# A mixture-of-experts gather handed on in two halves, with the rank products regrouped

**Profile.** One profiled execution on the slowest core, in us unless ns is written; L12 is line 12 of the kernel. 1 busy time (PEld: TensorE's weight loads), 2 busy tenths in 40 slices (PEclk: granted clock), 3 DMA queues, 4 the chain that ended last, 5 costly groups with the idle time before them and its releaser, 6 DMA issues.

```text
span 1827.9 us, 26401 instructions
## 1 busy us (share of the span) xinstructions
PE 1747.4 (96%) x10404; PEld 1524.0 (83%) x10404; DVE 1521.3 (83%) x1285; ACT 1219.8 (67%) x949; POOL 127.2 (7%) x140
## 2 busy tenths in 40 slices
PE   8999999999999999999999999999999999999997
PEld 7977899999899999988877877778777787778775
DVE  5787656679555676677999999999999999999997
ACT  5455444443333345445788888889888898888985
POOL 1255000000000000431000000000000000000000
PEclk9999999999999999999999999999999999999998
DMA  7521345554354555326799999999999999999994
GB/s 284 191 94 70 138 173 190 202 240 161 110 202 172 189 214 198 125 87 250 308 428 427 428 428 428 428 429 428 429 428 428 429 428 429 428 428 428 429 428 171
DMA packets 40645, 544.13 MB, mean 298 GB/s; under 512 B 4624, under 2 KB 4752, under 8 KB 5904
## 3 DMA queue, kind: packets, MB, share of 16 engines
q1 hardware_dynamic: 40592, 543.39, 72.4%
HBM read 542.33 MB, written 1.05 MB: 297 GB/s over the span
## 4 chain that ended last, share of the span: by engine, by line
PE 60%; DMA 15%; issue 6%; ACT 5%; DVE 4%; POOL 0%; DVEq 0%; ACTq 0%; POOLq 0%; SPq 0%
PE psum L1412 18%; DMA ring<-in_w 15%; PE psum L987 12%; PE psum L837 7%; PE psum L997 6%; PE psum L1426 4%; ACT arena_r L1823 3%; PE psum L1441 2%; PE psum L880 2%; DVE ring_r L2340 1%; PE psum L1176 1%; PE psum L897 1%; PE psum L1350 1%; PE psum L1314 1%; PE psum L848 1%
## 5 line engine op out<-in xcount | busy, mean ns | idle before, releaser
L2340 DVE TENSOR_TENSOR ring_r<-ring,arena_r 128x4096 fp32r<-128x4096 f32 x192 | 847.4, 4422 | 15.4 <-ACT arena_r L1823 11.7
L1823 ACT ACTIVATE arena_r<-ring 128x4096 fp32r<-128x4096 f32 x188 | 682.5, 3630 | 63.9 <-DMA ring<-in_w 63.3
L1412 PE MATMUL psum<-arena_r,stream_r 128*128 128x512 f32 x1024 | 410.5, 401 | 11.0 <-DVE stream_r L2429 9.4
L1412 PE MATMUL psum<-ring_r,stream_r 128*128 128x512 f32 x1024 | 402.9, 393 | 0.0
L1412 PEld LDWEIGHTS psum<-arena_r,stream_r 128*128 128x128 f32 x1024 | 194.8, 190 | 55.6 <-DVE ring_r L2340 11.5
L1610 ACT ACTIVATE arena_r<-ring 128x3072 fp32r<-128x3072 f32 x40 | 111.0, 2774 | 187.5 <-DMA ring<-in_ffn 187.5
L1412 PEld LDWEIGHTS psum<-ring_r,stream_r 128*128 128x128 f32 x1024 | 194.7, 190 | 39.0
L987 PE MATMUL psum<-arena_r 128*128 128x256 f32 x672 | 190.2, 283 | 0.0
L987 PE MATMUL psum<-stream_r,ring_r 128*128 128x256 f32 x672 | 190.2, 283 | 0.0
L987 PE MATMUL psum<-stream_r,arena_r 128*128 128x256 f32 x672 | 190.1, 283 | 0.0
L1441 PE MATMUL psum<-arena_r 128*128 128x512 f32 x512 | 161.2, 396 | 11.3 <-DVE arena_r L2488 10.4
(11 more groups left out here) (336 smaller groups left out, 2687.7 us busy)
## 6 DMA issues: line engine op xcount, KB each, us to landing
ring<-in_w SPq DMA_DIRECT2D x192, 2048.0 KB, 12.8
ring<-in_ffn SPq DMA_DIRECT2D x44, 1536.0 KB, 6.4
ring<-in_w_in SPq DMA_DIRECT2D x8, 2048.0 KB, 7.9
ring<-in_in_w SPq DMA_DIRECT2D x7, 2048.0 KB, 12.5
ring<-in_out_w SPq DMA_DIRECT2D x7, 2048.0 KB, 8.1
ring<-in_l_in SPq DMA_DIRECT2D x8, 1536.0 KB, 8.7
ring<-in_proj SPq DMA_DIRECT2D x2, 2048.0 KB, 8.2
ring<-in_misc SPq DMA_DIRECT2D x1, 1632.0 KB, 8.8
```

The costliest lines, as they stand in the source:

```text
L1412: last = mm(dst, xg[:, k, :], b[:, k * D_EXPERT:(k + 1) * D_EXPERT], start=(k == 0 and b is u_hi), stop=(k == KD - 1 and b is u_lo))
L1823: A(w_hi[u % HI_SLOTS], ring[:, MOE_SLOT[at], :], ACT.Copy).then_inc(m_hi, 1)
L2340: V.tensor_tensor(ring_r[MOE_SLOT[u % NM]][:, :], raw, w_hi[u % HI_SLOTS].bitcast(F32), ALU.subtract).then_inc(m_lo, 1)
```

**Old kernel.**

- time, median of 3 runs: 1828.56 us (1828.12 to 1831.13)
- the profiled execution: 1829.66 us, span 1827.9 us
- TensorE matmul busy: 1747.4 us (96%)
- TensorE weight load busy: 1524.0 us (83%)
- VectorE busy: 1521.3 us (83%)
- ScalarE busy: 1219.8 us (67%)
- GpSimd busy: 127.2 us (7%)
- DMA, whole span: 544.13 MB, mean 298 GB/s
- DMA, slices 21 to 39 of the page's 40: 427 to 429 GB/s each

**Computes.**

```python
def hier_moe(h, w_group, b_group, w_expert, b_expert, w1, w3, w2):
    g_prob = jax.nn.softmax((hf @ w_group) + b_group, axis=-1)
    g_w, g_idx = lax.top_k(g_prob, 1)
    e_logits = ((hf @ w_expert) + b_expert).reshape(T, N_GROUPS, EXPERTS_PER_GROUP)
    e_sel = e_logits[jnp.arange(T), g_idx[:, 0]]
    top_v, top_i = lax.top_k(e_sel, TOP_K)
    gate = (g_w * jax.nn.softmax(top_v, axis=-1)).reshape(-1)
    ...
    def expert_block(args):
        xb, e = args
        return (jax.nn.silu(xb @ w1[e]) * (xb @ w3[e])) @ w2[e]
    ...
    out = jnp.zeros((T + 1, D)).at[row_token].add(row_gate[:, None] * ys)
```

**Change tried.** The ranks come from two products in place of three (the triangle with both token tiles at once, and ones with the first tile added onto the second half). The products for the totals of the groups move behind the ranks, into a bank of their own, and their maximum moves behind the first selection. The first gather is written to two PSUM banks, four feature chunks each, with a semaphore for each half; VectorE writes the high and the low part of each half by itself, the first half between its two searches for a maximum. Unit 0 waits for each half ahead of its four chunks. The filling products go from 5 to 4 ahead of the gather, and the 3 behind it are left out.

```diff
--- before.py
+++ after.py
@@ -439,6 +439,7 @@
         r_sub, r_exp, r_gate, r_pass = sem("r_sub"), sem("r_exp"), sem("r_gate"), sem("r_pass")
         e_masked = sem("e_masked")
         x_rows, m_sel, m_xg, m_xg_hi, m_xg_lo = sem("x_rows"), sem("m_sel"), sem("m_xg"), sem("m_xg_hi"), sem("m_xg_lo")
+        first_half, first_high, r_totals = sem("first_half"), sem("first_high"), sem("r_totals")
         m_gate_mm, m_sel_turned, m_selT, m_gate = sem("m_gate_mm"), sem("m_sel_turned"), sem("m_selT"), sem("m_gate")
         m_hi, m_lo, m_unit, m_silu, m_h = sem("m_hi"), sem("m_lo"), sem("m_unit"), sem("m_silu"), sem("m_h")
         m_raw, m_fold, m_hT_hi, m_hT_lo = sem("m_raw"), sem("m_fold"), sem("m_hT_hi"), sem("m_hT_lo")
@@ -660,6 +661,7 @@
         NU = len(UNITS)
 
         H1_BANK, H3_BANK, Y_BANK, T_BANK, SMALL_BANK, XG_BANK, S_BANK = 0, 1, (4, 5), 6, 7, 3, (2, 3, 7, 4)
+        FIRST_BANK = Y_BANK[1]
 
         def hi_lo_passes(x_hi, x_lo, u_hi, u_lo):
 
@@ -1394,11 +1396,9 @@
             occupy(6)
             pe.wait_ge(r_gate, 1)
             begin("rank")
-            mm(bank("rank")[:, 0:8], strict, g_hot[:, 0, :], start=True, stop=True)
-            mm(bank("rank")[:, 8:16], ones, g_hot[:, 0, :], start=True, stop=False)
-            mm(bank("rank")[:, 8:16], strict, g_hot[:, 1, :], start=False, stop=True)
-            mm(bank("rank")[:, 16:24], ones, g_hot[:, 0, :], start=True, stop=False)
-            end("rank", mm(bank("rank")[:, 16:24], ones, g_hot[:, 1, :], start=False, stop=True))
+            mm(bank("rank")[:, 0:16].rearrange("p (a b) -> p a b", a=NT), strict, g_hot[:, :, :], start=True, stop=False,
+               skip_group_check=True)
+            end("rank", mm(bank("rank")[:, 8:16], ones, g_hot[:, 0, :], start=False, stop=True, skip_group_check=True))
             def expert_in(u, n):
 
                 kind, e = MOE[u]
@@ -1408,6 +1408,8 @@
                 dst = psum[:, H1_BANK if kind == "w1" else H3_BANK, :]
                 u_hi, u_lo = w_hi[u % HI_SLOTS], ring_r[MOE_SLOT[u]]
                 for k in range(KD):
+                    if u == 0 and k % 4 == 0:
+                        pe.wait_ge(m_xg_lo, n * 2 + (k // 4 + 1))
                     for b in (u_hi, u_lo):
                         last = mm(dst, xg[:, k, :], b[:, k * D_EXPERT:(k + 1) * D_EXPERT], start=(k == 0 and b is u_hi),
                                   stop=(k == KD - 1 and b is u_lo))
@@ -1443,14 +1445,18 @@
                                       stop=(e == PER_GROUP - 1 and j == NE - 1 and b is u_lo))
                 last.then_inc(m_unit, 1)
 
+            def gather_part(ks, bank_of):
+
+                for k in ks:
+                    for tc in range(NT):
+                        last = mm(psum[:, bank_of, k * CAP:(k + 1) * CAP], xn[:, tc, k * P:(k + 1) * P], sel_g[:, tc, 0:CAP],
+                                  start=(tc == 0), stop=(tc == NT - 1))
+                return last
+
             def gather(n):
 
                 pe.wait_ge(m_sel, n + 1)
-                for k in range(KD):
-                    for tc in range(NT):
-                        last = mm(psum[:, XG_BANK, k * CAP:(k + 1) * CAP], xn[:, tc, k * P:(k + 1) * P], sel_g[:, tc, 0:CAP],
-                                  start=(tc == 0), stop=(tc == NT - 1))
-                last.then_inc(m_xg, 1)
+                gather_part(range(KD), XG_BANK).then_inc(m_xg, 1)
 
             def gates_of(n):
                 for tc in range(NT):
@@ -1476,16 +1482,19 @@
                                   start=(part_y is y_hi), stop=(part_y is y_lo))
                     last.then_inc(m_sc, 1)
 
-            occupy(5)
+            for tc in range(NT):
+                last = mm(psum[:, SMALL_BANK, 0:8], ones, g_hot[:, tc, :], start=(tc == 0), stop=(tc == NT - 1))
+            last.then_inc(r_totals, 1)
+            occupy(4)
             pe.wait_ge(x_rows, NT)
-            gather(0)
+            pe.wait_ge(m_sel, 1)
+            gather_part(range(KD // 2), FIRST_BANK).then_inc(first_half, 1)
+            gather_part(range(KD // 2, KD), XG_BANK).then_inc(m_xg, 1)
             pe.wait_ge(r_pass, 1)
             passes = pe.value_load(passes_i[0:1, 0:1], min_val=1, max_val=T // CAP)
-            occupy(3)
             with pe.Fori(0, passes) as p:
                 with pe.Fori(0, N_GROUPS) as g:
                     n = pe.snap(p * N_GROUPS + g)
-                    pe.wait_ge(m_xg_lo, n + 1)
                     for u, (kind, e) in enumerate(MOE):
                         if kind == "w2":
                             expert_out(u, n)
@@ -2399,9 +2408,9 @@
             step(last)
 
             dve.wait_ge(*O.ready("rank"))
-            step(V.tensor_tensor(rank8[:, :, :], bank("rank")[:, 0:16].rearrange("p (a b) -> p a b", a=NT), g_hot[:, :, :],
-                                 ALU.mult))
-            drain("rank", V.tensor_reduce(most, bank("rank")[:, 16:24], AX_X, ALU.max))
+            drain("rank", V.tensor_tensor(rank8[:, :, :], bank("rank")[:, 0:16].rearrange("p (a b) -> p a b", a=NT),
+                                          g_hot[:, :, :], ALU.mult))
+            dve.wait_ge(*O.drained("rank"))
             step(V.tensor_reduce(rank, rank8[:, :, :], AX_X, ALU.add))
 
             def select(group, n):
@@ -2414,20 +2423,31 @@
 
             select(0, 0)
 
+            dve.wait_ge(r_totals, 1)
+            step(V.tensor_reduce(most, psum[:, SMALL_BANK, 0:8], AX_X, ALU.max))
             step(V.tensor_scalar(passes_f, most, float(CAP), 1.0, ALU.is_gt, ALU.add))
             for full in range(2, T // CAP):
                 step(V.scalar_tensor_tensor(passes_f, most, float(full * CAP), passes_f, ALU.is_gt, ALU.add))
             V.tensor_copy(passes_i[:, :], passes_f).then_inc(r_pass, 1)
 
             first_max(e_sel[:, :, :], e_eq1, e_f1, e_m1, e_hot1)
+
+            def first_gathered(ks, bank_of):
+                half = psum[:, bank_of, ks.start * CAP:ks.stop * CAP].rearrange("p (k c) -> p k c", k=KD // 2)
+                V.tensor_copy(xg[:, ks, 0:CAP], half).then_inc(first_high, 1)
+                dve.wait_ge(first_high, 1 if ks.start == 0 else 2)
+                V.tensor_tensor(xg[:, ks, CAP:P], half, xg[:, ks, 0:CAP].bitcast(F32), ALU.subtract).then_inc(m_xg_lo, 1)
+
+            dve.wait_ge(first_half, 1)
+            first_gathered(slice(0, KD // 2), FIRST_BANK)
             step(V.scalar_tensor_tensor(e_rest[:, :, :], e_hot1[:, :, :], NEG, e_sel[:, :, :], ALU.mult, ALU.add))
             first_max(e_rest[:, :, :], e_eq2, e_f2, e_m2, e_hot2)
             V.tensor_tensor(e_d, e_m2, e_m1, ALU.subtract).then_inc(r_sub, 1)
 
             def gathered_lo(n):
-                dve.wait_ge(m_xg_hi, n + 1)
+                dve.wait_ge(m_xg_hi, n)
                 V.tensor_tensor(xg[:, :, CAP:P], psum[:, XG_BANK, :].rearrange("p (k c) -> p k c", k=KD),
-                                xg[:, :, 0:CAP].bitcast(F32), ALU.subtract).then_inc(m_xg_lo, 1)
+                                xg[:, :, 0:CAP].bitcast(F32), ALU.subtract).then_inc(m_xg_lo, 2)
 
             def gates_in_fold(n):
                 dve.wait_ge(m_gate_mm, n + 1)
@@ -2436,8 +2456,7 @@
                                 ALU.mult).then_inc(m_gate, 1)
 
             dve.wait_ge(m_xg, 1)
-            V.tensor_copy(xg[:, :, 0:CAP], psum[:, XG_BANK, :].rearrange("p (k c) -> p k c", k=KD)).then_inc(m_xg_hi, 1)
-            gathered_lo(0)
+            first_gathered(slice(KD // 2, KD), XG_BANK)
 
             dve.wait_ge(r_exp, 1)
             step(V.tensor_reduce(g_sum, g_exp[:, :, :], AX_X, ALU.add))
```

**After the run.** The edit hardly moved the run time (-0.19%).

The changed kernel takes 1825.38 us (median of 18 runs, 1824.48 to 1827.88) and the kernel before 1828.39 us (median of 18 runs, 1827.12 to 1832.62): 3.0 us less by the medians. The ratio estimated from these runs is 0.9981 (3.5 us less) with a 95% interval of 0.9975 to 0.9988, that is 2.2 to 4.6 us less. The profiled execution took 1825.38 us, with a span of 1823.6 us (before 1827.9).

What follows compares the result with a forecast made beforehand. Weight loads were taken to bound the kernel from the first expert unit on. Terms 0.67 + 0.21 + 1.58 = 2.46, plus up to 0.2 pipelining, less some loop entry, gave about 2.4 us less: 1826.2 us, range 1824.0 to 1828.6.

Steps and rivals of the forecast that it cites:

- the end follows the first load and nothing else: Whole kernel: the end moves with the end of unit 0, just ahead of the loop's first load, and nothing else.
- The sum for the stream itself: Expert loop: 186 loads of 2.10 MB at 428 GB/s take about 911 us, the last landing near 1799.7.
- The term for the ranks: Ahead of the gather: three of five products go, 0.67 us, and VectorE's part of the totals' maximum, 0.21 us.
- The term for the halves: Between gather and unit 0: 1.58 us of steps and hand-overs not waited for, plus up to 0.2 of pipelining.
- some loop entry: Ahead of unit 0: an unsized deduction for loop entry that the three filling products hid.
- the first eight products need not wait: Start of unit 0: its first eight products skip the 0.70 + 0.70 and the hand-overs, 1.58 us.
- the second half is ready before it is needed: Inside unit 0: second half ready near 880.1 us, before PE needs it at 880.4.
- VectorE gains less than TensorE: Unit 2: VectorE gains only 0.9 us, so PE waits some 0.5 us for the low half.
- the load queue stays full: During unit 2's wait: the load queue has about 2 us in hand and stays full.
- The prediction's way to a slower kernel: Loop entry (0.96 us idle on ScalarE) exposed on PE, late second half, emptied load queue: about 1829.5 us.

**Why the prediction held, point by point.**

**The main cause.** The first load that the expert loop issues came 2.59 us sooner, and the rest of the kernel, a load stream at 428 GB/s, followed it. In the kernel before it was 13.82 us from the issue of the final norm's row (untouched by the change) to that load, in the changed kernel 11.23 us: 0.81 us of the gain lie ahead of the gather (fewer rank products) and 1.78 us between the gather and unit 0 (the gather handed on in halves). Seven traces of seven kernels put 942.2 to 944.4 us between that load and the end of the span, whatever stood ahead of it. The time fell from 1828.39 to 1825.38 us, by 3.0 us (interval 2.2 to 4.6), and the 2.59 us by which the load moved are inside the interval. The forecast was 2.4 us less and 1826.2 us, with a range of 1824.0 to 1828.6. That the end follows one for one is carried by the times and not by the two traces alone: in the changed one the part behind the load was 1.0 us longer (943.6 against 942.6), which is within what this part differs between traces.

**That the end follows the first load and nothing else** held where it was tried, to within what the traces and times can tell. With 24 more filling products ahead of the loop the first load came 4.32 us later and the time rose by 3.5 us (interval 1.6 to 5.1), with 942.2 us from load to end. With 20 filling products once inside the stream, 4.83 us of TensorE's time, the time was 1829.15 against 1828.78 us and the DMA engines stayed full. TensorE shows 96% busy in the page, and still 4.83 us of its time at this one place in the stream were free, to within 2 us (the upper end of the time's interval). At the very end TensorE can matter: in the trace of the kernel with the regrouped ranks alone the last chain ran on TensorE from 1788.95 us on, at a granted clock of 0.66 from 1790 to 1795 us, and this trace has the longest part behind the first load, 944.4 us. The sum for the stream itself left something out: 885.26 us and 911 us of loading make 1796.3 us, not 1799.7, since the engines are not busy from the issue on (0 GB/s until 886 us, 229 and 180 GB/s in the two microseconds behind it). That start-up stands in both kernels and hardly touches their difference.

**The term for the ranks** was put at 0.67 us for three products less ahead of the ranks and 0.21 us for the maximum taken out. The gather started 2.03 us after the end of the group choice (870.28 to 872.31) in place of 2.84 (872.98 to 875.82): 0.81 us. The first term measured 0.67. The second was mis-sized: the maximum did go, but the step ahead of it now hands over by another semaphore and the reduction behind started 0.27 us after it, in place of some 0.20 from step to step, so the term was worth 0.14. With this part alone in the kernel the stretch from the row to the first load was 13.01 us, 0.81 less than before.

**The term for the halves** was put at 1.58 us plus up to 0.2 us of pipelining with the gather, less some loop entry. It measured 1.78 us between gather and unit 0, and 1.80 us with the halves alone in the kernel and the old rank products put back (the stretch from the row to the first load was 12.02 us). What was to make it shorter, the pass count's register and the entry into the loops that the three filling products had hidden, cost TensorE nothing: unit 0's first product follows the gather's last without idle time, while VectorE stands 0.76 us and ScalarE 0.96 us at the same place. That is why the stage gave 2.6 and not 2.4 us. The Trainium skill, "TensorE: Matmul & The Clock Gate", in its table of specifications, gives TensorE a queue of 64 instructions and the other engines 8. By that, as a reading and not something shown, TensorE's sequencer may run ahead of the array through these steps during the gather of 32 records; the trace agrees in that no gap appears (0 us on TensorE), but no run here changed the depth or showed the mechanism.

**That the gain is the overlap, not the smaller steps**, was in the prediction as "the first eight products need not wait", and was shown by letting unit 0 wait for both halves: unit 0 then stood idle for 1.37 us and the stretch grew from 11.23 to 12.80 us, giving back 1.57 of 1.80 us. Cutting the steps in two made them dearer: a high or a low part took 0.69 to 0.70 us whole and 0.42 us for half the columns, 0.84 for both. The Trainium skill, "VectorE: DVE Perf Modes", in the section on the TRN2 errata, gives a float32 addition of two inputs (N + 151) / 0.96 ns; that is 691 ns for 512 columns and, as an estimate by the same formula, 424 ns for 256. The low part is such a two-input step, a subtraction with one input in PSUM, and the trace agrees with 0.69 and 0.42 us.

**That the second half is ready before it is needed**, with 0.3 us to spare, held with 0.44 us (877.37 against 877.81), though 1.2 us of routing steps stand between the halves on VectorE.

**That VectorE gains less than TensorE** held too: its split of the third unit started 11.10 us after the row's issue (868.74 to 879.84), before 12.05 (871.44 to 883.49), 0.95 us sooner, and TensorE waited 0.47 us for that unit's low half. That the load queue stays full meanwhile held nearly: from 3 to 8 us behind the first load the engines moved 390 GB/s (share 0.93), where the kernel before moved 413 (0.97), which makes some 0.3 us of loading lost, an estimate from these two rows; from 888 us on they were full. The prediction's way to a slower kernel, 1829.5 us, needed a pause of TensorE at the loop entry, a late second half and a wait that empties the queue: the first two were absent, and the third was worth these 0.3 us.

**What to carry to other kernels.**

Find the event that starts the stage with the fixed pace, here the issue of the first load behind the prefetched ones, and count a change first by how far it moves that event; a delay of 4.83 us a little later cost nothing that the runs could see. When a product chain waits for a tile that is passed on in two steps, cut the tile along the contraction and let the first products wait for their own part only; here the cut, with the first half's steps beside the gather, was worth 0.2 us without the separate waits, and these 1.6 more. Measure gains of this size from an event just ahead of the change, not from the start of the span, and look at the granted clock of the stages that two traces have in common.

**What the runs showed that had not been expected.**

The place ahead of the change moved by 2.93 us between executions: the row's issue stood at 868.51 to 868.76 us in four traces and at 870.52 to 871.44 us in three, in stages whose code the edits left alone; the kernel before and two edits of it that touch only TensorE's later work had 871.44, 871.12 and 868.51. The spread arises early, by the issuing queue's timeline of the kernel before and of the kernel with products inside the stream:

```profile
26.70 0.33 SPq L681 DMA_DIRECT2D ring<-in_kv_up  x1
...
170.92 15.35 SPq L681 DMA_DIRECT2D ring<-in_ffn  x4
```

```profile
24.52 0.33 SPq L681 DMA_DIRECT2D ring<-in_kv_up  x1
...
168.12 15.32 SPq L681 DMA_DIRECT2D ring<-in_ffn  x4
```

They are 2.18 us apart at the load of `kv_up` and 2.80 us at the first feed-forward loads, and 2.93 us apart at the row; from 170 us on they keep step within 0.15 us. The traces also show what goes with it, TensorE's granted clock in two early windows. These are the windows of the kernel before, of the changed kernel and of the kernel with products inside the stream:

```profile
10.00:20.00 10.00, 6.89 (x37) 6.45 (x36) 7.88 (x11) 8.70 (x11) 0.00 (x0) 0.68 1.04 444
120.00:125.00 5.00, 5.00 (x17) 3.95 (x17) 4.79 (x10) 0.19 (x1) 2.23 (x1) 0.71 0.00 0
```

```profile
10.00:20.00 10.00, 6.93 (x44) 6.57 (x43) 7.88 (x11) 8.64 (x11) 0.00 (x0) 0.83 1.04 444
120.00:125.00 5.00, 5.00 (x29) 4.12 (x28) 4.93 (x6) 0.66 (x2) 3.19 (x1) 1.00 0.19 33
```

```profile
10.00:20.00 10.00, 6.62 (x50) 5.98 (x49) 7.69 (x11) 8.91 (x11) 0.00 (x0) 1.00 1.03 440
120.00:125.00 5.00, 5.00 (x29) 3.98 (x28) 4.93 (x5) 0.92 (x3) 3.44 (x1) 1.00 0.26 43
```

The load of `kv_up` came at 26.70 and 26.55 us in the two traces whose clock was 0.68 and 0.67 of full speed from 10 to 20 us, at 25.51 to 25.79 us in the four with 0.83, and at 24.52 us in the one with 1.00. From 120 to 125 us the clock was 0.71 to 0.80 in the three traces that reached the row late, and 1.00 in the four that reached it early. These are means of the two levels, 1.2 and 2.4 GHz. Ahead of the first window TensorE had been busy for 6.5 to 7.4 of 10 us, ahead of the second for 3.8 of 5 us, with no difference between the traces whose clock fell and the others; why it fell in some stays open, and no run tried it.

The spread is larger than the change's whole effect. The profiled span is 4.3 us shorter (1827.9 to 1823.6): 2.70 us of that lie ahead of the row, 2.59 between the row and the first load, and 1.0 us is lost again behind it.
